# Adding an expert layer's second gathered rows on TensorE by a diagonal, and storing each expert's output in two transfers

### What does this kernel compute?

```python
h = h + mixer(rms_norm(h))
t = rms_norm(h, m_norm[layer]).reshape(B * S, D)
# in hier_moe: combine[token, expert] holds two weights per token
for e in range(N_EXPERTS):
    hdn = jax.nn.silu(t @ w_gate[e]) * (t @ w_up[e])
    y = y + combine[:, e:e + 1] * (hdn @ w_down[e])
h = h + y
...
return rms_norm(h, final_norm)
```

### What does the change do?

For tiles 1, 2 and 3 VectorE no longer adds the second gathered rows. VectorE builds, per layer, four diagonal matrices of the second weights (`diag`, 128x128), and TensorE multiplies each tile's second rows by its diagonal, accumulating into the PSUM banks that already hold the last expert's rows. Tile 0 keeps its three passes. An expert's output is stored in two transfers in place of six. GpSimd enters the overflow branch before the stores have landed and waits for them behind it. Layer 1's weight loads from the fifth block on wait for layer 0's gathers. ScalarE waits for all of a layer's stores behind its last copy.

```diff
-        Y_STORES = 6
+        Y_STORES = 2
+        BY_PE = (1, 2, 3)
         def added(layer, i, k):
-            return 3 * (NT * layer + i) + k + 1
+            ends = [2 if t in BY_PE else 3 for t in range(NT)]
+            return sum(ends) * layer + sum(ends[:i]) + (min(k, 1) if i in BY_PE else k) + 1
...
+                    if layer and n == RAW:
+                        sp.wait_ge(E["x_loaded3"], outputs_loaded(0, 3))
                     load(src, layer * L_BLOCKS + n)
...
                 y_out(E, I + NE - 1)
+                act.wait_ge(E["y_stored"], 16 * Y_STORES * (NE - 1) * (layer + 1))
...
+                for i in range(NT):
+                    ts(diag[:, i, :], ident[:, :], w12[:, 1, i:i + 1], None, ALU.mult).then_inc(V["diag_ready"], 1)
             def combine(layer, i, terms=range(3)):
                 for k in terms:
+                    if k == 1 and i in BY_PE:
+                        continue
...
-                                        y_sb[:, BN * n:BN * (n + 1)], start=True, stop=True)
+                                        y_sb[:, BN * n:BN * (n + 1)], start=True, stop=i not in BY_PE)
+                    if i in BY_PE:
+                        pe.wait_ge(V["diag_ready"], 2 * NT * (layer + 1))
+                        pe.wait_ge(E[f"x_loaded{i}"], outputs_loaded(layer, i))
+                        for n in range(2):
+                            ins = te.matmul(last_banks(layer, i)[:, BN * n:BN * (n + 1)], diag[:, i, :],
+                                            y_rows[COMBINE.index((i, 1))][:, BN * n:BN * (n + 1)], start=False, stop=True)
                     ins.then_inc(M["last_done"], 1)
...
-                    for n in range(2):
-                        pool.dma_start(table[bass.ds((i - 1) * CAP, HALF), D // 2 * n:D // 2 * (n + 1)],
-                                       y2[HALF * n:HALF * (n + 1), 0:D // 2]).then_inc(E["y_stored"], 16)
-                    for n in range(4):
-                        pool.dma_start(table[bass.ds((i - 1) * CAP + HALF, REST), D // 4 * n:D // 4 * (n + 1)],
-                                       y2[REST * n:REST * (n + 1), D // 2:D - 2 * P]).then_inc(E["y_stored"], 16)
-                pool.wait_ge(E["y_stored"], 16 * Y_STORES * (NE - 1) * (layer + 1))
+                    first = (i - 1) * CAP
+                    pool.dma_start(table[bass.ds(first, HALF), :].rearrange("t (n c) -> n t c", n=2),
+                                   y2[:, 0:D // 2]).then_inc(E["y_stored"], 16)
+                    pool.dma_start(table[bass.ds(first + HALF, REST), :].rearrange("t (n c) -> n t c", n=4),
+                                   y2[:, D // 2:D - 2 * P]).then_inc(E["y_stored"], 16)
...
                 over_loop(pool, layer, tile)
                 pool.sem_inc(G["over_ended"], 1)
+                pool.wait_ge(E["y_stored"], 16 * Y_STORES * (NE - 1) * (layer + 1))
```

More of the change, by code:

```diff
@@ L1347, in combine @@
                     else:
-                        dve.wait_ge(V["combined"], added(layer, i, k - 1))
+                        dve.wait_ge(V["combined"], added(layer, i, k) - 1)
                     if k < 2:
@@ L1476, in rstd_row_sums @@
             def rstd_row_sums(event):
-                pe.wait_ge(V["diag_ready"], NT * (event // 2 + 1))
+                pe.wait_ge(V["diag_ready"], NT * (event + 1))
                 for i in range(NT):
```

### What did one profiled run look like?

One profiled execution on the slowest core, in us unless ns is written; L12 is line 12 of the kernel. 1 busy time (PEld: TensorE's weight loads), 2 busy tenths in 40 slices (PEclk: granted clock), 3 DMA queues, 4 the chain that ended last, 5 costly groups with the idle time before them and its releaser, 6 DMA issues.

```text
span 1177.9 us, 17936 instructions
## 1 busy us (share of the span) xinstructions
PE 1091.2 (93%) x7473; PEld 653.0 (55%) x7473; DVE 508.9 (43%) x939; ACT 282.1 (24%) x459; POOL 263.6 (22%) x373
## 2 busy tenths in 40 slices
PE   6999999998999999995999988998988999999992
PEld 5688877773443334432788866776853334444430
DVE  3465238444533333325423346664253433333327
ACT  3441434320000000004332126664110000000012
POOL 1200031005344432113000004340023433332221
PEclk9899999998999999997999998999998999999996
DMA  8543100548899999997123310004178999999955
GB/s 312 132 153 119 36 1 19 222 189 326 347 420 422 421 422 424 422 414 293 37 73 106 107 36 1 1 1 161 40 271 315 421 422 421 423 422 423 422 220 201
DMA packets 68699, 283.24 MB, mean 240 GB/s; under 512 B 15048, under 2 KB 15216, under 8 KB 44064
## 3 DMA queue, kind: packets, MB, share of 16 engines
q1 hardware_dynamic: 47440, 239.32, 50.7%
q0 software_dynamic: 15232, 38.69, 9.0%
q10 hardware_dynamic: 5968, 4.40, 1.1%
HBM read 259.96 MB, written 22.41 MB: 240 GB/s over the span
## 4 chain that ended last, share of the span: by engine, by line
PE 79%; DVE 7%; issue 5%; POOL 4%; DMA 3%; ACT 1%; SPq 1%; POOLq 0%; DVEq 0%
PE ps L1789 43%; PE ps L1463 10%; PE ps L1465 10%; PE ps L1464 10%; POOL xn_r L2190 1%; PE ps L1691 1%; DMA xn<-output_table,pos 1%; DVE h L1350 1%; DVE raw L1398 1%; DVE xn_r L1402 1%; PE ps L1917 1%; POOL xn_r L2185 1%; POOL pad_r L2185 1%; PE ps L1606 1%; SPq L520 1%
## 5 line engine op out<-in xcount | busy, mean ns | idle before, releaser
L1789 PE MATMUL ps<-raw,s_f 128*32 128x256 f32 (+1 forms) x1536 | 184.1, 457 | 7.2 <-issue 5.9
L1789 PE MATMUL ps<-w_f,s_f 128*32 128x256 f32 (+1 forms) x1536 | 174.8, 453 | 1.8 <-issue 1.8
L1789 PE MATMUL ps<-xT_f,s_f 128*32 128x256 f32 (+1 forms) x1344 | 149.9, 451 | 0.0
L1164 DVE TENSOR_TENSOR pad<-pad,ps 128x256 f32<-128x256 f32 x32 | 13.5, 422 | 310.1 <-ACT pad L764 310.1
L1789 PEld LDWEIGHTS ps<-raw,s_f 128*32 128x32 f32 (+1 forms) x1536 | 69.0, 119 | 116.1 <-issue 97.2
L1789 PEld LDWEIGHTS ps<-w_f,s_f 128*32 128x32 f32 (+1 forms) x1536 | 69.6, 119 | 95.6 <-issue 74.0
L1789 PEld LDWEIGHTS ps<-xT_f,s_f 128*32 128x32 f32 (+1 forms) x1344 | 60.5, 119 | 91.4 <-issue 75.1
L907 DVE SCALAR_TENSOR_TENSOR w_lo<-raw,gainT,w_hi 128x512 fp32r<-128x512 f32 x88 | 60.2, 748 | 113.2 <-ACT w_hi L572 113.2
L1463 PE MATMUL ps<-w_hi,xT_hi 128*128 128x512 f32 x240 | 97.8, 407 | 9.3 <-DVE xT_lo L950 4.1
L1174 DVE STREAM_TRANSPOSE s_f<-pad 32x128 f32<-32x128 f32 x256 | 102.9, 402 | 4.1
L2149 POOL DMA_DIRECT2D output_table<-pad x60 | 33.4, 561 | 303.3 <-ACT pad L770 292.4
(11 more groups left out here) (290 smaller groups left out, 1477.3 us busy)
## 6 DMA issues: line engine op xcount, KB each, us to landing
raw<-in_m_w_down SPq DMA_DIRECT2D x28, 1024.0 KB, 17.2
w_f<-in_m_w_down SPq DMA_DIRECT2D x28, 1024.0 KB
xT_f<-in_m_w_gate SPq DMA_DIRECT2D x26, 1024.0 KB
xT_f<-in_m_w_up SPq DMA_DIRECT2D x26, 1024.0 KB
raw<-in_m_w_gate SPq DMA_DIRECT2D x18, 1024.0 KB, 7.2
raw<-in_m_w_up SPq DMA_DIRECT2D x18, 1024.0 KB, 9.9
w_f<-in_m_w_gate SPq DMA_DIRECT2D x18, 1024.0 KB
w_f<-in_m_w_up SPq DMA_DIRECT2D x18, 1024.0 KB
```

Of the source, the lines that this page charges most:

```text
L1789: ins = te.matmul(ps[rows * n:rows * (n + 1), bank + kind, 0:width // parts], stationary(k, kind), weights(k, parts, n), start=k == 0, sto ...
```

### How long did it take before?

| | before |
|---|---|
| median of 3 runs | 1178.37 us (1176.02 to 1182.87) |
| profiled execution | 1179.75 us, its span 1177.9 us |
| PE busy | 1091.2 us, 93% |
| DVE busy | 508.9 us, 43% |
| POOL (GpSimd) busy | 263.6 us, 22% |
| store issues L2149 / L2152 | mean 561 ns, x60 / mean 505 ns, x120 |
| granted TensorE clock, 547 to 586 us / 1150 to 1178 us | 0.83 / 0.63 |

### Faster or slower?

Change in run time: +7.2%.

The changed kernel takes 1268.62 us (median of 10, 1255.31 to 1270.69) against 1180.01 us for the kernel before, run beside it: a ratio of 1.0723, 95% interval 1.0682 to 1.0764. It is slower by 7%; forecast was 1170.7 us, with 3% for slower.

A forecast was written before the change was run, and what follows sets the result against it. The wait for the last stores and gathers was taken to bound both layers' ends, with TensorE binding layer 0's dense stage after it. 1178.4 - 6.2 - 1.5 gave 1170.7 us, range 1165.5 to 1175.

The forecast's parts named there:

- since the landing itself stays: End of layer 1: the stores' landing time was taken as unchanged, putting the first gather 2.3 us earlier.
- its strongest way to slower: Diagonal matmuls waiting at half clock delay layer 0 by 5 us, eating layer 1's gain: 1178 us; within 0.5% had 0.31.
- The end of layer 1: After layer 1's last expert: earlier first gather and fewer VectorE passes, together about 6 us gained.
- earlier gathers: End of layer 1: first gather 2.3 us earlier, from cheaper store issue and the overflow branch running while stores land.
- three passes off VectorE: End of layer 1: three of twelve adding passes of about 1.3 us leave VectorE, 3.9 us; TensorE should keep up.
- The end of layer 0: After layer 0's last expert: gathers about 2.5 us earlier, dense stage bound by TensorE; 1.5 us gained.
- The pairs of tiles 2 and 3: Layer 0's dense stage: these diagonal matmul pairs lie inside TensorE's unbroken work and cost 3.6 us.
- came back from the clock: End of layer 0: TensorE's shorter wait before the first transposes may return up to 3 us of half-clock work.
- the 1.8 us of shorter issue: End of layer 1: issuing two stores on GpSimd costs about 1.2 us in place of 3.0.
- the prediction's terms: Gains at the two layer ends: 6.2 us in layer 1 and 1.5 us in layer 0.

### Why was the prediction wrong?

**The main cause.** The two new stores, and of them the wide one of 256 KB: its destination is 2 x 64 runs of 512 numbers, and with 2 entries in its first dimension it is carried by two of the 16 DMA engines. So beside the weight loads the pair of stores lands 17 to 22 us after the start of its second issue, while an expert takes 15.8 us, and ScalarE may not copy the next expert's output into the one buffer before it has landed. The copy waited 370.7 us for stores (0 before). Shown by: the two stores alone in the kernel before, 1265.5 us against 1181.4; the six stores put back, 1182.6 us; the same bytes in two stores with 16 entries first, 1177.0 us; the late stores kept and a second buffer given to the copy, 1192.7 us.

**That two engines carry it** is read from counts and times, as the trace doesn't name the engine of a packet. Beside its data the wide store brings 448 packets of 8 bytes. They are 14 x 32, where 32 is half of the store's 64 packets of 4 KB; with 4 entries 192 are 12 x 16; in the narrow store (128 KB, 4 entries, 32 packets of 4 KB) 96 are 12 x 8; with 16 entries there are none. Each fits one small packet on every engine without data for each packet on an engine with data. The times agree: of the last store of the changed kernel, with no load beside it, the packets of 4 KB that start after 1232.0 us form two chains, in each one packet every 0.155 us, and at most two overlap. In the last pair of stores with 4 entries in both up to 8 overlap, with 16 entries up to 16. In the same place the DMA row of the changed kernel shows one to two tenths of 16 engines and some 46 to 68 GB/s (1228.1 to 1235.3 us in 40 slices; DMA is the busy share in tenths):

```profile
DMA  3030360034523223321211111111111100000000
GB/s 46 0 23 23 23 69 0 1 92 69 115 91 91 91 114 159 137 91 68 91 46 68 68 46 46 46 46 46 68 68 46 46 24 23 23 1 0 0 0 0
```

The small packets are a sign of this more than the cause of the late landing: those of that store had ended by 1228.1 us, where this window begins, and its data went on to 1234.4 us. The Trainium skill's page "DMA: Bandwidth & Descriptors" (section "Rules for kernel authors") says that an outermost dimension of fewer than 16 entries confines a DMA to at most that many engines; the runs with 2, 4 and 16 entries agree, with waits of 8.07, 5.79 and 2.49 us before the first gather at the end of layer 1.

**The step that failed** was "since the landing itself stays": the prediction priced the two stores by GpSimd's issue (1.2 us in place of 3.0) and took their landing as given. The issue was near that (1.6 us with the change, 1.1 us with two stores to a flat destination of 128 entries). The landing did not stay. At the end of layer 1, with no load beside them, the six plain transfers land 1.72 us after the start of their last issue and the two new ones 8.50 us (from the chain that ended last, before and after):

```profile
1141.82 1.72 DMA output_table<-pad
...
1226.49 8.50 DMA output_table<-pad
```

Beside the weight loads the two took 17 to 22 us.

**The place was wrong too.** The prediction looked for the effect at the ends of the layers, and its strongest way to slower was the diagonal matmuls delaying layer 0. But 77 of the 90 us lie between the first and last copy of the two layers' experts, where the prediction had nothing. The line that closes the loop stood in the source and not in the profile: the copy waits for the stores of the expert before, a wait that cost nothing as long as a store landed within 15.8 us.

**The end of layer 1: right, once the stores are harmless.** Forecast was a gain of about 6 us from earlier gathers and three passes off VectorE. With two flat stores it took 33.9 us from the last copy to the end in place of 39.7: 5.8 us. Two errors offset each other in that sum: the first gather came 3.0 us earlier where 2.3 was forecast, and VectorE's additions shrank from 17.2 to 14.2 us, 3.0 of the 3.9 forecast. With the six stores put back and the rest of the change kept it took 37.2 us, a gain of 2.5. With the stores as changed, the gathers came so late that TensorE had idled 8.16 us before its first diagonal pair, which took 3.75 us at a granted clock of 0.50 and not 1.8; VectorE waited for it, and the stretch took 43.3 us.

**The end of layer 0: the sign was wrong.** Forecast was 1.5 us gained. With two flat stores and with the six stores put back it took 57.0 and 57.1 us from the last copy to the row sums behind the first dense stage, in place of 55.4: 1.7 us lost. Tile 0's sum was ready 18.8 us behind the last copy with flat stores and 21.3 us before, as forecast. But the diagonal pair of tile 1 stands ahead of tile 0's transposes in TensorE's order, waits for its own gathers, and ran 3.75 us at a granted clock of 0.50 (flat stores), so the transposes began 21.8 us behind the copy against 21.4 before. The pairs of tiles 2 and 3 then cost their 3.6 us as counted, and less came back from the clock than that, though it was granted 0.91 from 547 to 586 us in place of 0.83.

**The rest** brought less than forecast. Without the 1.8 us of shorter issue the prediction's terms come to 5.9 us of gain, 0.5%. With the six stores put back, the diagonals, the branch moved, and the weight loads held back made 1.0002 of the time before, interval 0.9981 to 1.0023: no gain clear of noise, and not 0.5%.

### What carries over to other kernels?

Before merging transfers, look at the first dimension of the destination's pattern: with 2 or 4 entries there, one large store ran on a few engines here and landed far later than several plain ones of the same bytes; with 16 or 128 it did not. Price a store by its landing and not by its issue, and look for everyone who waits for it, also where that wait is zero in the profile: a buffer used again every 15.8 us is a deadline. After such a change, a packet count that grows while the bytes stay is the first line to read.

### What did the runs show of the hardware that was not expected?

- A store on two engines brought 448 packets of 8 bytes beside its 64 of 4 KB, one on four brought 192, one on 16 none. Once the copy had a second buffer and no longer waited for the stores, the experts still took 12 us more than before, with the loads at 410 GB/s in place of 422. In that run's trace the times of the 8- and 16-byte packets add up to 10 us of all 16 engines, so they may account for most of it; no run took them away alone.
- The same pair of stores landed in 8 us with no load beside it and in 17 to 22 us beside them. Among the stores on the changed kernel's chain, in its one trace, the landing goes with the share of the 16 engines that the weight queue takes meanwhile: 7.8 to 8.5 us at under 8%, 10.3 to 12.8 us at 68 to 74%, 17.4 to 22.4 us at 75 to 95%. Of its DMA queues in a stretch of 22 us of layer 0's experts (packets, MB, share of 16 engines):

```profile
q1 hardware_dynamic: 1136, 8.30, 91.4%
q0 software_dynamic: 819, 0.80, 10.5%
```

  A weight packet occupies its engine for 0.914 x 16 x 22 / 1136 = 0.28 us on average. If each of the 32 store packets of an engine lets one weight packet pass, that adds 32 x 0.28 = 9 us, an estimate from this row, the low end of the 9 to 14 us seen. The Trainium skill's page "DMA: Bandwidth & Descriptors" (section "Queues, rings and completion order") says that an engine takes its queues in turn, packet by packet; the trace agrees as far as those 9 us go, but no run changed the load alone.
- Four engines were not quite enough: at 192 small packets the copy still waited 8 times, 40.4 us, and the kernel took 1198.4 us.
